# FFN inputs without their rows' factor, and the first mixer's heads in rounds of three stages

**Profile.** The page is one execution under the profiler, slowest core; times in us unless marked ns, Lnnn a source line. Parts: engine busy times, 40 slices in busy tenths (PEclk is TensorE's granted clock), DMA queues, the critical chain, the costliest instruction groups (busy, mean ns, idle before and its releaser), DMA issues. The chain is left out here.

```text
span 1168.8 us, 13926 instructions
## 1 busy us (share of the span) xinstructions
PE 1123.3 (96%) x5748; PEld 942.0 (81%) x5748; DVE 694.4 (59%) x793; ACT 586.1 (50%) x828; POOL 21.4 (2%) x35
## 2 busy tenths in 40 slices
PE   5999999999999999999999999999899999999997
PEld 4888887899989986777778888877778877888886
DVE  4644554676767777776666445446665656555443
ACT  4543434554567765664455434345566535343333
POOL 0000000000001110000000000000000000000000
PEclk9999999899999999999999999999999999999999
DMA  9656653655566544445456565554633345566550
GB/s 306 213 180 189 195 193 115 218 179 180 176 188 199 185 154 167 143 123 184 146 185 210 183 195 195 183 152 140 203 109 126 131 139 182 181 191 197 187 180 36
DMA packets 132206, 202.74 MB, mean 173 GB/s; under 512 B 5760, under 2 KB 98816, under 8 KB 131888
## 3 DMA queue, kind: packets, MB, share of 16 engines
q1 hardware_dynamic: 129328, 190.68, 50.6%
q0 software_dynamic: 2816, 11.18, 2.8%
HBM read 200.76 MB, written 1.08 MB: 173 GB/s over the span
## 5 line engine op out<-in xcount | busy, mean ns | idle before, releaser
L913 DVE TENSOR_TENSOR WL<-RAW,WH 128x2048 fp32r<-128x2048 f32 (+1 forms) x181 | 406.2, 2265 | 111.1 <-ACT WH L437 111.1
L437 ACT ACTIVATE WH<-RAW 128x2048 fp32r<-128x2048 f32 (+1 forms) x181 | 338.5, 1888 | 12.6 <-DMA RAW<-in_w_out 3.7
L1479 PE MATMUL PS<-WH,XTH 128*128 128x512 f32 (+1 forms) x676 | 267.3, 395 | 0.0
L1481 PE MATMUL PS<-WH,XTL 128*128 128x512 f32 (+1 forms) x676 | 263.4, 390 | 0.0
L1480 PE MATMUL PS<-WL,XTH 128*128 128x512 f32 (+1 forms) x676 | 262.8, 389 | 0.0
L1479 PE MATMUL ACC<-WH,KTH 128*128 128x512 f32 (+1 forms) x476 | 188.7, 396 | 5.7 <-DVE WL L913 3.5
L1481 PE MATMUL ACC<-WH,KTL 128*128 128x512 f32 (+1 forms) x476 | 185.8, 390 | 0.0
L1480 PE MATMUL ACC<-WL,KTH 128*128 128x512 f32 (+1 forms) x476 | 185.4, 390 | 0.0
L1481 PEld LDWEIGHTS PS<-WH,XTL 128*128 128x128 f32 x676 | 126.8, 188 | 26.5
L1479 PEld LDWEIGHTS PS<-WH,XTH 128*128 128x128 f32 x676 | 127.0, 188 | 24.9 <-issue 0.5
L1480 PEld LDWEIGHTS PS<-WL,XTH 128*128 128x128 f32 x676 | 127.1, 188 | 24.6
(11 more groups left out here) (264 smaller groups left out, 1283.0 us busy)
## 6 DMA issues: line engine op xcount, KB each, us to landing
RAW<-in_w_in SPq DMA_DIRECT2D x50, 1024.0 KB, 5.2
RAW<-in_ffn_w_gate SPq DMA_DIRECT2D x44, 512.0 KB, 4.0
RAW<-in_ffn_w_up SPq DMA_DIRECT2D x44, 512.0 KB, 5.0
RAW<-in_ffn_w_down SPq DMA_DIRECT2D x22, 1024.0 KB, 4.9
RAW<-in_w_gate SPq DMA_DIRECT2D x22, 512.0 KB, 4.0
RAW<-in_w_up SPq DMA_DIRECT2D x22, 512.0 KB, 5.0
RAW<-in_w_down SPq DMA_DIRECT2D x11, 1024.0 KB, 4.9
RAW<-in_ssd_w_branch SPq DMA_DIRECT2D x8, 1024.0 KB, 5.0
```

The costliest lines, as they stand in the source:

```text
L437: nc.scalar.activation(WH[:, s, 0:n], RAW[:, s, 0:n], ACT.Copy).then_inc(w_hi, 1)
L913: tt(WL[:, s, 0:n], RAW[:, s, 0:n], WH[:, s, 0:n].bitcast(F32), ALU.subtract).then_inc(w_lo, 1)
L1479: mm(ps, stat_hi, mov_hi, start=first, stop=False)
L1481: return mm(ps, stat_lo, mov_hi, start=False, stop=last)
```

**Old kernel.**

| | before |
|---|---|
| time, median of 3 runs | 1169.39 us (1167.99 to 1169.9) |
| the profiled execution | 1170.61 us, its span 1168.8 us |
| TensorE, matmul (PE) | busy 1123.3 us, 96% |
| TensorE, weight load (PEld) | busy 942.0 us, 81% |
| VectorE (DVE) | busy 694.4 us, 59% |
| ScalarE (ACT) | busy 586.1 us, 50% |
| DMA | 202.74 MB, mean 173 GB/s |
| mean granted TensorE clock | 0.990 |

**Computes.**

```python
def swiglu(x, w_gate, w_up, w_down):
    return (jax.nn.silu(x @ w_gate) * (x @ w_up)) @ w_down

# first block, one layer
h = h + 0.5 * rmsnorm(swiglu(rmsnorm(h, ffn1_pre_g), ffn1_w_gate, ffn1_w_up, ffn1_w_down), ffn1_post_g)
u = rmsnorm(h, mix_pre_g)
z, xbc, dt_raw, q, k, v, gate_logits = jnp.split(u @ w_in, IN_SPLITS, axis=-1)
y_ssd = ssd_branch(z, xbc, dt_raw, ...)                 # ends with y @ ssd_w_branch
y_att = diff_attn_branch(q, k, v, ...)                  # softmax of two maps, their difference @ v, @ da_w_branch
gates = jax.nn.sigmoid(gate_logits + gate_b).reshape(b, L, 2, D)
merged = gates[:, :, 0] * y_ssd + gates[:, :, 1] * y_att
h = h + rmsnorm(merged @ w_out, mix_post_g)
h = h + 0.5 * rmsnorm(swiglu(rmsnorm(h, ffn2_pre_g), ...), ffn2_post_g)
# second block: h + mixer(rmsnorm(h)), then h + swiglu(rmsnorm(h)), then a last rmsnorm
```

**Patch.** In the norms of the three FFNs and of the start, `xn` multiplies by the gain alone; the row's factor is put on behind the gate and up products (`scale=` of the Silu, and one operand of the product on VectorE). The last three down units of an FFN go tile by tile, with the last hidden half in a place of its own, and the transposes of the next norm's first tile can stand before the last products (`then`). In the first mixer three gate groups are loaded ahead of the SSD branch. The heads go in rounds: scores of head q, transposes of head q-1, values of head q-2; between them stand quarter pieces of the gates (`gate_piece`) and tile pieces of the SSD branch (`ssd_piece`, with pairs of units). The gates are made of a Tanh, and the merges run in place.

```diff
-U_SSDW = U_GATE0 + 2
-U_GATE = U_SSDW + 8
+U_GATE = [U_GATE0, U_GATE0 + 2, U_GATE0 + 4]
+U_SSDW = U_GATE[2] + 2
+U_GATE += [U_SSDW + 8]
...
 # ScalarE
+                junk = JUNK if n in (0, 2, 4) else XN[:, t, :]
+                own.link(nc.scalar.activation(junk, H[:, t, :], ACT.Square, accum_out=SS[:, t:t + 1]))
...
-                        nc.scalar.activation(SG[:, t, :], PS[4 + t][:, 0:256], ACT.Silu).then_inc(gate_ok, 1)
+                        act.wait_ge(rstd_ok, 4 * f + t + 1)
+                        nc.scalar.activation(SG[:, t, :], PS[4 + t][:, 0:256], ACT.Silu,
+                                             scale=RS[:, t:t + 1]).then_inc(gate_ok, 1)
...
                 if m in (0, 2, 4):
                     ln_exp()
+                if m in (1, 3):
+                    if m == 1:
+                        y_rstd(m, unit, 0, half)
+                        y_rstd(m, unit, 1, half)
+                    xn_hi(m + 1, 0)
+                    h_rstd(m + 1, 0)
+                    h_rstd(m + 1, 1)
+                    nc.scalar.preload_act_table(next_table)
+                    xn_hi(m + 1, 1)
+                    split_hi()
+                    return
...
+            for q in range(10):
+                if q < 8:
+                    head_exp1(q)
...
+                elif q == 4:
+                    ssd_kt_hi(2)
+                    split_hi()
+                    ssd_kt_hi(3)
...
+                if q >= 2:
+                    if q == 9:
+                        ln_exp()
+                        split_hi()
+                    head_square1(q - 2)
+                if 1 <= q <= 8:
+                    head_keep1(q - 1)
...
 # VectorE
-                dve.wait_ge(rstd_ok, NT * n + t + 1)
+                if n in (1, 3):
+                    dve.wait_ge(rstd_ok, NT * n + t + 1)
+                elif n == 0:
+                    dve.wait_ge(x_loaded[t], 16)
+                else:
+                    dve.wait_ge(h_done, NT * (n - 1) + t + 1)
...
+                        ins = tt(XN[:, t, a], H[:, t, a], GPRE[:, a], ALU.mult)
...
+            for q in range(10):
+                if 1 <= q <= 8:
+                    head_diff1(q - 1)
+                if q < 8:
+                    head_max1(q)
...
+                elif q == 4:
+                    kt_lo(2)
+                    split_lo()
+                    gate_add(0)
+                    kt_lo(3)
...
+                elif q == 8:
+                    split_lo()
+                    ssd_merge(0)
+                elif q == 9:
+                    ssd_merge(1)
+                if q >= 2:
+                    o_keep(q - 2)
...
 # TensorE, end of an FFN
-                down(FF_STEPS - 3)
-                turn_hidden(FF_STEPS - 1)
...
+                s = FF_STEPS - 3
                 for t in range(NT):
-                    for n in range(2):
+                    for n in range(3):
                         c = u0 + FF_AT["d", s + n]
+                        if t == 0 and n == 1:
+                            turn_hidden(FF_STEPS - 1)
                         pe.wait_ge(w_lo, c + 1)
                         pe.wait_ge(hT_lo, n0 + s + n + 1)
-                        ins = rows_part(c, [(0, t), (1, t)], False, n == 1, half=(s + n) % 2)
+                        half_at = 2 if n == 2 else (s + n) % 2
+                        rows_part(c, [(0, t)], False, n == 2, half=half_at)
+                        if t and n == 2 and then:
+                            then()
+                        ins = rows_part(c, [(1, t)], False, n == 2, half=half_at)
...
 # TensorE, the heads
+            def ssd_piece(s, i):
+                pe.wait_ge(k_lo, s + 1)
+                pair_rows(U_SSDW + s // 2 * 2, i, s % 2, s % 2, s < 2, s >= 6)
...
+            head_scores1(2)
+            gate_piece(2, 1, 0)
+            head_values1(0)
+            gate_piece(2, 1, 1)
...
+            ssd_turn(0)
+            head_turn1(1)
+
+            head_scores1(3)
+            ssd_piece(0, 0)
+            head_values1(1)
+            ssd_turn(1)
+            ssd_piece(0, 1)
+            pe.wait_ge(g_logit, 4)
+            ssd_piece(1, 0)
+            head_turn1(2)
...
-            by_pairs(8, U_DAW, XN, turned=True, then=first_merged)
-            by_pairs(12, U_WOUT, V, ready=lambda s: pe.wait_ge(merged, (1, 3, 2, 4)[s]), turned=True)
+            by_pairs(8, U_DAW, XN, ready=heads_ready, turned=True, then=first_merged)
+            by_pairs(12, U_WOUT, BUF1, ready=lambda s: pe.wait_ge(merged, (1, 3, 2, 4)[s]), turned=True)
+            first_tile(2)
             norm(2, U_FFN2)
-            ffn(1, U_FFN2)
+            ffn(1, U_FFN2, then=lambda: first_tile(3))
...
-            by_pairs(20, U_OUT2, BUF2, ready=lambda s: pe.wait_ge(merged, 4 + (1, 3, 2, 4)[s]), turned=True)
+            by_pairs(20, U_OUT2, BUF2, ready=lambda s: pe.wait_ge(merged, 4 + (1, 3, 2, 4)[s]), turned=True, then=lambda: first_tile(4))
```

More of the change, by code:

```diff
@@ L113 @@
 CHUNK.update({U_QKV + 8 + 2 * i: len(CHUNK) + i for i in range(2)})
-CHUNK[U_GATE0] = len(CHUNK)
-CHUNK.update({U_GATE + 2 * i: len(CHUNK) + i for i in range(3)})
+CHUNK.update({u: len(CHUNK) + i for i, u in enumerate(U_GATE)})
 CHUNK.update({U_FFN2 + FF_AT["a", j]: len(CHUNK) + j for j in range(FF_STEPS)})
@@ L241, in program @@
         SG = SCR[:, 0:512].rearrange("p (t c) -> p t c", t=NT)
+        JUNK = SCR[:, 0:1024]
+        LASTH, LASTL = (x[:, 0:4, P:2 * P] for x in (XTH, XTL))
         HS = SCR[:, 512:1024].rearrange("p (t c) -> p t c", t=NT)
@@ L480, in ffn @@
                         hidden_hi(j - 1)
[L481 removed]
+                    if j:
                         split_hi()
@@ L517, in boundary @@
                     return
-                if m in post_no:
-                    y_rstd(m, unit, 1, half)
+                y_rstd(m, unit, 1, half)
                 xn_hi(m + 1, 0)
                 h_rstd(m + 1, 1)
-                if next_table:
-                    nc.scalar.preload_act_table(next_table)
                 xn_hi(m + 1, 1)
@@ L654, in _ @@
                     u += 1
[L655 to L689, removed]
+            def ssd_kt_hi(s):
+                if s >= 2 and s % 2 == 0:
+                    act.wait_ge(tile_half, HALF[U_SSDW + s - 2])
+                kt_hi(s, U_SSDW + s - 1 if s % 2 else 0)
+            def gate_tanh(n, count):
+                act.wait_ge(g_logit, count)
+                a = BUF1[:, :, n * 512:(n + 1) * 512]
+                nc.scalar.activation(a, a, ACT.Tanh, scale=0.5).then_inc(gates_ok, 1)
@@ new lines, in head_exp1 @@
+            def head_exp1(h):
+                act.wait_ge(s_ready, h + 1)
+                for m in range(2):
+                    for i, ks in enumerate((slice(0, P), slice(P, 3 * P))):
+                        n = 2 * i + m
+                        ins = nc.scalar.activation(SMAP[:, m, ks], SMAP[:, m, ks], ACT.Exp, scale=0.125,
+                                                   bias=SM[:, 4 + n:5 + n], accum_out=SM[:, 8 + n:9 + n])
+                        if i == 0:
+                            own.inc(ins)
+                    ins.then_inc(p_exp, 1)
@@ new lines, in head_keep1, with head_square1 @@
+            def head_keep1(h):
+                act.wait_ge(p_turned, h + 1)
+                nc.scalar.activation(PT, PS[6][:, 0:384], ACT.Copy).then_inc(p_kept, 1)
+            def head_square1(h):
+                act.wait_ge(o_kept, h + 1)
+                for i in range(NT):
+                    own.wait()
+                    own.inc(nc.scalar.activation(SQJ[:, i * P:(i + 1) * P], XN[:, i, h * P:(h + 1) * P], ACT.Square,
+                                                 accum_out=SS[:, i * 8 + h:i * 8 + h + 1]))
@@ L690, in _ @@
+            nc.scalar.preload_act_table_set("exp_and_others")
+            for q in range(10):
+                if q < 8:
+                    head_exp1(q)
+                if q == 0:
                     split_hi()
                     split_hi()
-                act.wait_ge(g_logit, 2 * n + 2)
-                s = BUF1[:, :, n * 512:(n + 1) * 512]
-                nc.scalar.activation(s, s, ACT.Sigmoid).then_inc(gates_ok, 1)
+                elif q in (1, 6, 7, 8):
+                    split_hi()
+                elif q == 2:
+                    split_hi()
+                    gate_tanh(1, 2)
+                    ssd_kt_hi(0)
+                elif q == 3:
+                    split_hi()
+                    ssd_kt_hi(1)
+                    gate_tanh(2, 4)
+                elif q == 4:
+                    ssd_kt_hi(2)
+                    split_hi()
+                    ssd_kt_hi(3)
+                elif q == 5:
+                    split_hi()
+                    gate_tanh(0, 6)
+                    ssd_kt_hi(4)
+                    split_hi()
+                if q == 6:
+                    ssd_kt_hi(5)
+                    ssd_kt_hi(6)
+                elif q == 7:
+                    ssd_kt_hi(7)
+                if q >= 2:
+                    if q == 9:
```

(241 more changed lines are left out.)

118 lines of the change are left out of this document (25 added, 93 removed).

**Outcome.** The edit cost 2.9% of the run time.

The changed kernel takes 1203.3 us (median of 4 runs, 1202.9 to 1203.38) against 1169.64 us for the kernel before: a ratio of 1.0289, 95% interval 1.0272 to 1.0305. It is slower by 34 us where 5 us of gain were forecast.

The account below looks back on a forecast made before the run. TensorE, busy 1123.3 of 1168.8 us, sets the end, so only its gaps count: 4 (heads) + 0.5 (second FFN) + 1 (third FFN) + 0.5 (start) = 6 us, less 1 for new waits, gives 1164.4 us, range 1158 to 1171.

Parts of the forecast that it names:

- The heads, 4 us of gain: First mixer, 430 to 540 us: values two rounds behind scores give helpers a round per link; 4 of 6 us gaps won.
- New waits, 1 us: Branch steps needing their turned tile within one piece may bring new waits; 1 us taken off the gain.
- The start, 0.5 us of gain: Start: VectorE idles 7.1 us for the gain row's transfer, not the row factor; only 0.5 us gained.
- The boundaries: Into the second FFN 0.5 us gained, into the third 1 us; after the first and second FFN about nothing.
- strongest way to a longer time: Behind FFNs, TensorE empty over 2 us, clock falls: two 2 us losses, six branch waits, 1177 us; slower had chance 0.14.
- Into the second FFN: Boundary near 600 us: second tile's squares on ScalarE still hold the first products, so dropping the row factor gives some 0.5 us.
- Into the third FFN: Boundary near 974 us: no such squares; 1 us won from a 0.47 us gap before transposes and 1.43 us after.

**Why the prediction was wrong.**

The main cause of the 34 us is the order of work in ScalarE's and VectorE's queues that the change brought with it, not the new order on TensorE. Two kernels show it. With the changed TensorE program kept and only the two queues of the heads' rounds reordered, so that the copy and split of a turned branch tile and the copy of a head's values stand ahead of the weight split and the gates, the time fell from 1203.3 to 1183.4 us. With the start's old order and two more such exchanges it was 1168.9 us, level with the kernel before (ratio 1.0, 0.999 to 1.0009).

**The heads, 4 us of gain.** The prediction held that with the values of a head two rounds behind its scores VectorE and ScalarE have a whole round for each link of a head's chain (maxima, exponents, copies, splits), so that TensorE wins back 4 of its 6 us of gaps there. This is the step that failed. A later use gives a link more time only if the engine starts it in that time. In the changed kernel a weight split, 1.9 us on ScalarE and 2.3 us on VectorE, stands ahead of small steps that TensorE waits for: in round 2 TensorE stood 8.86 us for a copy of 0.41 us whose input had been ready for over 11 us. The split on VectorE waited for ScalarE's, which stood behind the head's exponents, and these had stood 6.02 us for VectorE's maxima. The links of a round thus ran one behind the other, and a round took 15.1 us; with the queues reordered it took 11.1 us for the same work. From 430 to 540 us TensorE was busy for 91.8 us instead of 104.0, and the clock that was granted there fell to 0.91. The mixer became 25.9 us longer. I read TensorE's gaps and the amounts of work, and did not follow one round through the two in-order queues. Nor was the gain only hidden by the queues: with all orders put right the waits of the heads are 5.7 us in three pieces, where they were 5.5 us in 14.

**New waits, 1 us.** The prediction said that new waits can come where a branch step needs its turned tile within one piece. The place was right and the size was not: those waits were 8.6 us. They and the 13.4 us for the value copies cannot be counted apart: with the value copy alone put first, its wait fell to 2.2 us, the one for the tiles rose to 16.7, and the time (1200.7 us) did not move beyond its spread. With VectorE's order alone it was 1197.5 us. Both queues together gave 20 us; ScalarE's order alone was not tried.

**The start, 0.5 us of gain.** I looked at the first transposes, which indeed still wait for the gain row's transfer (VectorE idle for 7.3 us), and took the rest of the start as unchanged. But the change moves both square sums and the table load behind the second tile's copies, right ahead of the first Silu, where ScalarE has no time free. TensorE stood for 4.4 us at 34 us, then ran at a granted clock of 0.54 to 40 us. With the old order put back alone the wait went, the first FFN was 6.9 us shorter, and the time was 1198.1 us.

**The boundaries.** The prediction's strongest way to a longer time was that the new order leaves TensorE empty for over 2 us behind the first and the second FFN, and that the clock then falls. The gaps came, 2.25 us each. In the trace of the changed kernel the clock did not fall behind them (1.00 over 5 us from 213.98 and from 822.25 us), but that is no rule: with only the two queues of the rounds reordered, 0.66 was granted over the 5 us behind the same gap into the second mixer. So it went behind four of the 14 such gaps in the seven kernels that have them. Into the second FFN the prediction took 0.5 us. The second tile's squares on ScalarE still held the first products back, as it said, for 1.12 us; the second FFN became 1.4 us shorter because its first products ran at the full clock (1.00) where they had 0.57, which the prediction had not counted. Into the third FFN it took 1 us for earlier transposes; they waited 1.31 us at their new place instead of 0.47 us, and the second mixer became 1.8 us longer. Of these, 1.6 us lie behind a wait of 1.94 us that both kernels have, where the same 20 matmuls took 5.82 us instead of 4.23 at a lower granted clock (rows in the last section). The change is not shown to be the cause of that part.

The FFN part alone, with the first mixer as before, took 1176.7 us, 0.6% above the kernel before, and its first mixer 391.5 us against 392.4. The first mixer's loss is thus made in the mixer.

**What to carry to other kernels.**

When work moves on the engine that sets the end, write down for one round what the helper engines' queues hold between a step's input being ready and its result being needed: a long step whose result is not needed yet (here the weight splits of 1.9 and 2.3 us) belongs behind the short ones that free a buffer or feed the next product. A wait that names one small step is often only the last link; moving that step alone moved the wait and not the time. And a step taken off one path, as the square sums were, has to go where its new engine time is free.

**What the runs showed of the hardware.**

The length of a gap alone did not tell whether the clock falls. In the second mixer all eight kernels have a wait of 1.93 or 1.94 us ahead of the same products. In the kernel before, and then in the changed kernel:

```profile
834.10 0.50 PE L1479 MATMUL ACC<-WH,XTH 128*128 128x512 f32 x1 [1.94 <-ACT SCR L720]
...
838.33 0.46 PE L1852 MATMUL PS<-GAIN 64*128 64x128 f32 x2 [0.34 <-ACT GAIN L727]
```

```profile
864.46 0.50 PE L1584 MATMUL ACC<-WH,XTH 128*128 128x512 f32 x1 [1.94 <-ACT SCR L778]
...
870.28 0.46 PE L2039 MATMUL PS<-GAIN 64*128 64x128 f32 x2 [0.34 <-ACT GAIN L785]
```

The 4 us behind each (window, PE busy, count, granted clock, DMA share, GB/s):

```profile
834.10:838.10 4.00, 3.89 (x20) 1.00 0.54 206
```

```profile
864.46:868.46 4.00, 4.00 (x12) 0.63 0.53 204
```

At 1.00 the matmuls start every 0.23 us, at the lower level, 1.2 GHz, every 0.43 us. Over these 4 us four of the eight traces show 1.00 and the other four 0.57 to 0.66. Behind the 2.25 us gap into the second mixer it is the same; first the changed kernel, then the one with both queues of the rounds reordered:

```profile
822.25:827.25 5.00, 4.88 (x23) 1.00 0.37 121
```

```profile
801.36:806.36 5.00, 5.00 (x15) 0.66 0.35 122
```

After a shorter gap, 1.57 us in the kernel before, 0.57 was granted from 600 to 604 us:

```profile
600.00:604.00 4.00, 3.88 (x11) 0.57 0.53 213
```

Behind the 4.44 us wait in the first FFN the matmuls started every 0.43 us in all five traces that have it, for some 3 to 5 us. Over the heads of the changed kernel, with gaps of 0.8 to 8.9 us, the mean was 0.91. What decides it behind a gap of about 2 us stays open. One such fall cost 1.6 us (5.82 against 4.23 us), so differences of that size between single traces say little of a change. Four executions of one kernel, the one with the start's old order alone, took from 1194.67 to 1202.28 us, the shortest at the highest mean clock, 0.983, and the longest at the lowest, 0.976.
